# Attention with scores over three banks, the next maximum ahead of the normalisation, and modulation chunks in halves

**Trace summary.** One profiled execution on the slowest core, in us unless ns is written; L12 is line 12 of the kernel. 1 busy time (PEld: TensorE's weight loads), 2 busy tenths in 40 slices (PEclk: granted clock), 3 DMA queues, 4 the chain that ended last, 5 costly groups with the idle time before them and its releaser, 6 DMA issues.

```text
span 2397.7 us, 47495 instructions
## 1 busy us (share of the span) xinstructions
PE 2304.0 (96%) x19216; PEld 2064.4 (86%) x19216; DVE 1505.2 (63%) x2391; ACT 1047.8 (44%) x1635; POOL 299.2 (12%) x242
## 2 busy tenths in 40 slices
PE   7989999999998999899999999999999999999998
PEld 3858999999866899799898988999899988988997
DVE  3364566666545766666678454766766668565665
ACT  3254643543335533433455434433433464435333
POOL 0000000100000000000016327000000035345000
PEclk8999999999999999999999899999999998999999
DMA  7374544545355545355342224554444332225552
GB/s 293 127 280 174 214 173 184 184 164 179 114 212 199 204 184 184 130 188 185 108 168 104 80 72 166 208 184 184 169 186 180 122 123 71 90 85 198 185 184 104
DMA packets 65657, 392.27 MB, mean 164 GB/s; under 512 B 7280, under 2 KB 7536, under 8 KB 28272
## 3 DMA queue, kind: packets, MB, share of 16 engines
q1 hardware_dynamic: 64224, 383.81, 43.6%
q10 hardware_dynamic: 1008, 4.91, 0.5%
q0 software_dynamic: 288, 1.57, 0.2%
HBM read 389.22 MB, written 1.05 MB: 163 GB/s over the span
## 4 chain that ended last, share of the span: by engine, by line
PE 82%; DVE 7%; issue 4%; POOL 3%; ACT 3%; DMA 2%; SPq 0%; DVEq 0%; POOLq 0%; ACTq 0%
PE ps L2341 20%; PE ps L2343 10%; PE ps L2289 8%; PE ps L2290 8%; PE ps L2291 8%; PE ps L2295 3%; PE ps L2300 3%; PE ps L2296 3%; POOL t_lo L693 3%; PE ps L2426 2%; PE ps L2862 2%; PE ps L3003 1%; PE ps L2441 1%; DMA work<-in_wa 1%; DVE work L1593 1%
## 5 line engine op out<-in xcount | busy, mean ns | idle before, releaser
L2341 PE MATMUL ps<-h_parts,w_hi 128*128 128x512 f32 x2000 | 712.0, 398 | 1.0 <-DVE w_lo L1484 1.0
L2343 PE MATMUL ps<-h_parts,w_lo 128*128 128x256 f32 x2000 | 561.7, 281 | 0.0
L2341 PEld LDWEIGHTS ps<-h_parts,w_hi 128*128 128x128 f32 x2000 | 376.0, 188 | 88.6 <-DVE w_lo L1484 1.5
L2343 PEld LDWEIGHTS ps<-h_parts,w_lo 128*128 128x128 f32 x2000 | 378.0, 189 | 0.0
L1484 DVE TENSOR_TENSOR w_lo<-ring_a,w_hi 128x1024 fp32r<-128x1024 f32 x308 | 362.4, 1218 | 12.4 <-ACT w_hi L787 12.3
L2289 PE MATMUL ps<-hid_hi,d_hi 128*128 128x256 f32 x1232 | 349.0, 283 | 0.0
L2290 PE MATMUL ps<-hid_lo,d_hi 128*128 128x256 f32 x1232 | 348.8, 283 | 0.0
L2291 PE MATMUL ps<-hid_hi,d_lo 128*128 128x256 f32 x1232 | 348.6, 283 | 0.0
L820 ACT ACTIVATE sg<-sg 128x256 f32<-128x256 f32 x130 | 54.4, 418 | 649.8 <-DVE sg L1539 649.8
L787 ACT CAST w_hi<-ring_a 128x1024 fp32r<-128x1024 f32 x308 | 305.7, 1041 | 9.2 <-DMA ring_a<-in_wa 9.2
L1539 DVE TENSOR_REDUCE sg<-ps 128x256 f32<-128x512 f32 x130 | 89.8, 691 | 300.6 <-PE ps L2343 300.6
(11 more groups left out here) (394 smaller groups left out, 3850.5 us busy)
## 6 DMA issues: line engine op xcount, KB each, us to landing
ring_a<-in_wa SPq DMA_DIRECT2D x260, 1024.0 KB, 4.8
ring_d<-in_wd SPq DMA_DIRECT2D x154, 512.0 KB, 5.3
spares<-in_wa SPq DMA_DIRECT2D x14, 1024.0 KB, 6.2
ring_d<-in_wa SPq DMA_DIRECT2D x8, 1024.0 KB, 6.3
work<-in_wa SPq DMA_DIRECT2D x6, 1024.0 KB, 19.8
work<-in_small POOLq DMA_DIRECT2D x2, 768.0 KB, 4.7
c<-in_c ACTq DMA_DIRECT2D x1, 1045.0 KB, 6.8
x<-in_x ACTq DMA_DIRECT2D x1, 1024.0 KB, 12.7
```

The costliest lines, as they stand in the source:

```text
L2341: nc.tensor.matmul(out, w_hi[:, f % 2, part, k, :], h_parts[:, k], start=(k == 0), stop=False, skip_group_check=True)
L2343: mm = nc.tensor.matmul(out[:, 1, :], w_lo[:, f % 2, part, k, :], h_hi[:, k, :], start=False, stop=(k == KD - 1), skip_group_check=True)
```

**Starting point.**

| What | Before |
| --- | --- |
| median of 3 runs | 2396.1 us (2396.04 to 2401.4) |
| profiled execution: its time, its span | 2399.45 us, 2397.7 us |
| TensorE busy | 2304.0 us (96%) |
| VectorE busy | 1505.2 us (63%) |
| ScalarE busy | 1047.8 us (44%) |
| TensorE, 104 to 156 us (latent, layer 0) | 43.47 of 52 us |
| TensorE, 162 to 194 us (context, layer 0) | 27.11 of 32 us |
| TensorE, 690 to 745 us (latent, layer 1) | 48.01 of 55 us |

**Computes.**

```python
def windowed_gqa_with_context(q, k, v, kc, vc, sink):
    ...
    s_loc = jnp.where(valid[None, :, None, None], s_loc, NEG_INF)
    s_ctx = jnp.einsum('bnqkgd,bckd->bnkgqc', qb, kc).astype(jnp.float32) * scale
    logits = jnp.concatenate([s_loc, s_ctx, sink_column(sink, s_loc.shape[:-1])], axis=-1)
    p = jax.nn.softmax(logits, axis=-1)
    ...
    out = jnp.einsum('bnkgqj,bnjkd->bnqkgd', p_loc, vb) + jnp.einsum('bnkgqc,bckd->bnqkgd', p_ctx, vc)
    return out.reshape(B, S, ATTN_WIDTH)
...
    for i in range(DEPTH):
        mod_lat = jax.nn.silu(c) @ w_ada[i] + b_ada[i]
        mod_ctx = jax.nn.silu(c_ctx) @ w_ada[i] + b_ada[i]
```

**Patch.** The scores of consecutive heads go round banks 0, 1 and the one of banks 4 and 5 that the modulation does not use in this call, with four sets of the small columns instead of two. VectorE takes the maximum of a head before it normalises the head of the pair before. TensorE takes the heads one by one instead of by pairs, and does modulation chunks in halves: six halves in the first step, the rest over the seven others.

```diff
+ADA_AHEAD = 6
...
-        tiny = place(2, 8)
+        tiny = place(4, 8)
...
-            return range(first + count * w // PAIRS, first + count * (w + 1) // PAIRS)
+            upto = lambda n: 0 if n < 0 else ADA_AHEAD + (total - ADA_AHEAD) * n // (PAIRS - 1)
+            return [(first + i // 2, i % 2) for i in range(upto(w - 1), upto(w))]
...
+        def score_bank(l, which, s):
+
+            return (0, 1, 5 - ada_batch(l, which) % 2)[s % 3]
...
                 for w in range(PAIRS + 2):
-                    if w < PAIRS:
-                        for kv in range(2):
+                    for kv in range(2):
+                        if w < PAIRS:
                             exps(w, kv)
-                        for kv in range(2):
                             sinks(w, kv)
-                    if 1 <= w <= PAIRS:
-                        for kv in range(2):
+                        if 1 <= w <= PAIRS:
                             turned(w - 1, kv)
...
-                    if w < PAIRS:
-                        for kv in range(2):
+                    for kv in range(2):
+                        if w < PAIRS:
                             if which == 0:
                                 window(w, kv)
                             maximum(w, kv)
-                    if w < PAIRS:
-                        normalise(w, 0)
-                        normalise(w, 1)
-                    else:
-                        ada(ada_batch(l, which))
+                        if w:
+                            normalise(w - 1, kv)
+                ada(ada_batch(l, which))
...
-            def ada(g):
+            def ada(g, halves=(0, 1)):
...
-                for k in range(KD):
+                for k in range(halves[0] * STRIPS, (halves[-1] + 1) * STRIPS):
...
-                mm.then_inc(done, 1)
+                if 1 in halves:
+                    mm.then_inc(done, 1)
...
-                def scores(w):
-                    blk, j = w // 4, w % 4
-                    pe.wait_ge(at_exp, call * 16 + 2 * w)
-                    for kv in range(2):
...
+                def scores(w, kv):
+                    blk, j, s = w // 4, w % 4, 2 * w + kv
+                    if s == 2:
+                        pe.wait_ge(ada_free, ada_batch(l, which))
+                    if s >= 3:
+                        pe.wait_ge(at_exp, call * 16 + s - 2)
...
-                scores(0)
+                def modulation(some):
+                    for g, half in some:
+                        ada(g, (half,))
+
+                scores(0, 0)
+                scores(0, 1)
                 pe.wait_ge(fo_out, 2 * call + 2)
                 for w in range(PAIRS + 1):
+                    some = ada_halves(l, which, w) if w < PAIRS else []
+                    if w + 1 < PAIRS:
+                        scores(w + 1, 0)
                     if w:
-                        turn(w - 1)
-                    if w < PAIRS:
-                        for g in ada_steps(l, which, w):
-                            ada(g)
-                    else:
+                        turn(w - 1, 0)
+                    modulation(some[:1])
+                    if w:
+                        turn(w - 1, 1)
+                    ahead = 2 if w else 4
+                    modulation(some[1:ahead])
+                    if w + 1 < PAIRS:
+                        scores(w + 1, 1)
+                    modulation(some[ahead:])
+                    if w == PAIRS:
                         ada_turn(ada_batch(l, which))
-                    if w + 1 < PAIRS:
-                        scores(w + 1)
                     if w:
                         values(w - 1)
```

More of the change, by code:

```diff
@@ L475, in program, with ada_halves @@
             m += count // 2 if name not in ("out10", "out11") else 0
-        def ada_steps(l, which, w):
-            count = (ADA_STEP0, ADA_STEP1)[l]
+        def ada_halves(l, which, w):
+            total = 2 * (ADA_STEP0, ADA_STEP1)[l]
             first = ada_from[f"L{l}"] + which * ADA_STEP0
-            return range(first + count * w // PAIRS, first + count * (w + 1) // PAIRS)
+            upto = lambda n: 0 if n < 0 else ADA_AHEAD + (total - ADA_AHEAD) * n // (PAIRS - 1)
+            return [(first + i // 2, i % 2) for i in range(upto(w - 1), upto(w))]
         SPLIT_TILES = [2, 3, 4, 6, 7, 8, 9]
@@ L877, in exps @@
                         act.wait_ge(at_pn, g - 1)
-                    nc.scalar.activation(probs[:, kv, 0:n_keys], ps[:, kv, 0:n_keys], ACT.Exp, scale=HD ** -0.5,
-                                         bias=tiny[:, kv, 1:2], accum_out=tiny[:, kv, 2:3]).then_inc(at_exp, 1)
+                    s = 2 * w + kv
+                    nc.scalar.activation(probs[:, kv, 0:n_keys], ps[:, score_bank(l, which, s), 0:n_keys], ACT.Exp,
+                                         scale=HD ** -0.5, bias=tiny[:, s % 4, 1:2],
+                                         accum_out=tiny[:, s % 4, 2:3]).then_inc(at_exp, 1)
                 def sinks(w, kv):
-                    h = kv * 4 + w % 4
-                    nc.scalar.activation(tiny[:, kv, 3:4], vcol("sink", l * 8 + h), ACT.Exp,
-                                         bias=tiny[:, kv, 1:2]).then_inc(at_snk, 1)
+                    h, r = kv * 4 + w % 4, (2 * w + kv) % 4
+                    nc.scalar.activation(tiny[:, r, 3:4], vcol("sink", l * 8 + h), ACT.Exp,
+                                         bias=tiny[:, r, 1:2]).then_inc(at_snk, 1)
                 def turned(w, kv):
@@ L1581, in window @@
                     dve.wait_ge(at_sc, call * 16 + 2 * w + kv + 1)
-                    far = ps[:, kv, (1 - blk) * P:(2 - blk) * P]
+                    far = ps[:, score_bank(l, which, 2 * w + kv), (1 - blk) * P:(2 - blk) * P]
                     nc.vector.tensor_tensor(far, far, const1("win")[:, blk * P:(blk + 1) * P], ALU.add)\
@@ L1586, in maximum @@
                 def maximum(w, kv):
-                    g, at = call * 16 + 2 * w + kv, l * 8 + kv * 4 + w % 4
+                    s, at = 2 * w + kv, l * 8 + kv * 4 + w % 4
+                    g, r = call * 16 + s, s % 4
                     if which == 0:
@@ L1592, in maximum @@
                         dve.wait_ge(at_sc, g + 1)
-                    nc.vector.reduce_max(tiny[:, kv, 0:1], ps[:, kv, 0:n_keys], AX_X).then_inc(at_mx, 1)
+                    nc.vector.reduce_max(tiny[:, r, 0:1], ps[:, score_bank(l, which, s), 0:n_keys], AX_X)\
+                        .then_inc(at_mx, 1)
                     dve.wait_ge(at_mx, g + 1)
-                    nc.vector.tensor_scalar(tiny[:, kv, 1:2], tiny[:, kv, 0:1], -HD ** -0.5, negsink[:, at:at + 1],
+                    nc.vector.tensor_scalar(tiny[:, r, 1:2], tiny[:, r, 0:1], -HD ** -0.5, negsink[:, at:at + 1],
                                             ALU.mult, ALU.min).then_inc(at_nm, 1)
                 def normalise(w, kv):
-                    g, r = call * 16 + 2 * w + kv, kv
+                    g, r = call * 16 + 2 * w + kv, (2 * w + kv) % 4
                     dve.wait_ge(at_exp, g + 1)
@@ L1608, in normalise @@
                         dve.wait_ge(at_tr, g - 1)
-                    nc.vector.tensor_scalar(pn[:, r, 0:n_keys], probs[:, r, 0:n_keys], tiny[:, r, 5:6], None,
+                    nc.vector.tensor_scalar(pn[:, kv, 0:n_keys], probs[:, kv, 0:n_keys], tiny[:, r, 5:6], None,
                                             ALU.mult).then_inc(at_pn, 1)
@@ L2207, in ada @@
                     tiles, done = ring_a[:, c % 2], a_used
-                if i == 0 and b >= 2:
+                if i == 0 and b >= 2 and 0 in halves:
                     pe.wait_ge(ada_free, b - 1)
                 to = STRIP - 2 - 2 * i
-                for k in range(KD):
+                for k in range(halves[0] * STRIPS, (halves[-1] + 1) * STRIPS):
                     strip = slice(k % STRIPS * STRIP, (k % STRIPS + 1) * STRIP)
@@ L2562, in attention, with turn @@
                 pe.wait_ge(rope_out, l + 1)
-                def scores(w):
-                    blk, j = w // 4, w % 4
-                    pe.wait_ge(at_exp, call * 16 + 2 * w)
-                    for kv in range(2):
[L2568 to L2583, removed]
+                def scores(w, kv):
[4 more added lines that the diff above has]
+                        pe.wait_ge(at_exp, call * 16 + s - 2)
+                    half = slice(kv * HD, kv * HD + HD)
+                    q = qr[half, j, blk * P:(blk + 1) * P] if which == 0 else \
+                        raw[half, 1 + j, T + blk * P:T + (blk + 1) * P]
+                    nc.tensor.matmul(ps[:, score_bank(l, which, s), 0:n_keys], q, keys[half, :], start=True, stop=True)\
+                        .then_inc(at_sc, 1)
+                def turn(w, kv):
+                    g = call * 16 + 2 * w + kv
+                    pe.wait_ge(at_pn, g + 1)
+                    if g >= 2:
+                        pe.wait_ge(at_pt, g - 1)
+                    for b in range(n_keys // P):
```

(2 more changed lines are left out.)

**After the run.** The edit hardly moved the run time (+0.37%).

The changed kernel takes 2407.81 us (median of 8 runs, 2403.8 to 2409.4) against 2396.43 us of the kernel before (8 runs, 2396.04 to 2401.4): the ratio is 1.0037, with a 95% interval of 1.0028 to 1.0046. It is slower by some 9 to 11 us. The profiled execution took 2406.91 us, its span is 2405.1 us.

What follows compares the result with a forecast made beforehand. The prediction took TensorE's work in the attention to be on the path: 2396.1 us, less 11.4 of waits, plus 14.4 of added work, is 2399; with 1 us won at the first pairs, 2398 us, range 2389 to 2407.

Steps and rivals of the forecast that it cites:

- the outcome that was held likeliest: Whole kernel: within 0.3% of the old time, chance 0.60; faster by over 0.3% had 0.17, slower by over 0.3% 0.23.
- The waiting that is won: Attention passes: TensorE idles only before scores, waiting for both exponentials; up to 11.4 us to win, about 1 at first pairs.
- The scores apart: Attention passes: two heads' score products run side by side in different row halves; placed apart between transposes, they cannot.
- The price of it: Scores apart: 0.74 us more per pair (512 keys, 16 pairs), 0.32 us (256 keys, 8 pairs); together 14.4 us on TensorE.
- VectorE ... holds this ring together; the third bank and the maximum set ahead break the ring: Attention passes: VectorE takes the maximum, waits for the exponential, then normalises; breaking this ring frees up to 11.4 us.
- The strongest way to the other side: TensorE's waits before values and transposes, and the first pairs' fill, give back 8 us beyond 11.4, ending at about 2390 us.

**Why the prediction was right about the scores and short in size.**

The prediction put the changed kernel at 2398 us, some 2 us slower than before, with a range of 2389 to 2407. It took 2407.81 us, at the upper edge of that range, and the outcome that was held likeliest, a time within 0.3% of the old one (0.60), did not come: the ratio is 1.0037, with an interval of 1.0028 to 1.0046 whose lower end just reaches into it.

The main cause of the loss: the change takes TensorE's work in the attention apart into small pieces, above all the two heads' scores, and that costs more than the waiting it removes. A second cause is a ring of waits that the new order closed, through a subtraction that VectorE does at the front of each step. With only that subtraction moved to the end of the step, the kernel fell from 2407.81 to 2401.46 us. With the scores of six of every eight pairs put together again on top of that, it fell to 2386.46 us, by 15.0 us more, and was faster than the 2397.05 us of the kernel before measured beside it.

- *The waiting that is won.* The prediction said that up to 11.4 us of waiting before the scores, and about 1 us at the first pairs, would be won. TensorE's idle time in the three attention passes (latent and context of layer 0, latent of layer 1) fell by 12.3 us (20.96 to 8.67), and no score product waited for an exponential any more. That the two sums agree is partly luck. The prediction took TensorE to stand idle only before the scores; in the latent pass of layer 0 that was 5.0 of 8.44 us, and 2.4 us more stood before the values. And 17.8 us were to be had: with the subtraction moved, which opens the ring, the idle time is 3.17 us.
- *The scores apart.* The prediction said that the two heads' products run side by side in two halves of the rows and lose this when they are taken apart. That held: both heads' scores with 512 keys took 1.06 us together, and one head's alone 1.05. The Trainium skill (TensorE: Matmul & The Clock Gate, Part 3, on packing small matmuls) says that matmuls at different tile positions of the array run concurrently; the trace agrees with that.
- *The price of it, the first step that failed.* It was put at 0.74 us per pair with 512 keys and 0.32 us with 256, from the time that the columns take to flow, with 163 ns of pipeline depth paid once for both heads. The times from start to start give 2 x 1.05 - 1.06 = 1.04 us and 2 x 0.63 - 0.63 = 0.63 us. One head's scores take 1.05 us against 0.85 us of flow (2 x 0.426), so each of the two pieces pays some 0.2 us beyond its columns. The count was off the other way: the first pair of each pass stays together, so 14 and 7 pairs are parted and not 16 and 8. By these prices that is 19.0 us, an estimate, against the 14.4 us of the sum.
- *The other pieces, not in the sum at all.* The prediction added nothing for halves of modulation chunks or for transposes head by head. With the chunks whole again (and the subtraction moved) the kernel took 2397.66 us against 2401.46 us, 3.8 us less; half a chunk takes 0.57 us, a whole one 1.00. Transposes were not tried alone: 0.59 us per head against 1.02 us for both leaves 0.16 us a pair with 512 keys. So TensorE's busy time in the passes rose by 23.4 us and not by 14.4. Of the 22.0 us that are left of this with the subtraction moved (134.11 against 112.07), putting the scores together takes back 15.6 and whole chunks 3.4; no run shares out the other 3.0 us between the transposes and the one pair per pass whose scores still stood apart.
- *What a piece pays beyond its flow.* It is 0.14 us for half a chunk (2 x 0.57 - 1.00), 0.16 us for the transposes of a head and 0.20 us for its scores, and why is not shown. The Trainium skill (TensorEngine Tiling (Array Packing), Key Properties) says that a change of tiling mode drains TensorE. Scores, transposes, values and modulation each use another shape of the array (64*128, 128*128, 128*64 and 128*32 in the trace), so these figures would fit that; no run here separates it from a wait of the new instruction.
- *"VectorE ... holds this ring together; the third bank and the maximum set ahead break the ring".* The old ring did break, but a new one took its place in the context pass and in the first four pairs of layer 1, and the prediction had no term for it. There VectorE subtracts, at the front of each step, what ScalarE rounds behind an exponential and the copy of the last transposes. Before, these hung on normalisations that VectorE had done a whole step earlier. With the normalisation moved one step later they hang on the step that just ended, so the subtraction closes a ring: rounding, subtraction, two maxima and normalisations, exponential and sink, copy, rounding, 4.51 us a turn against 3.78 us per pair before. VectorE waited 12.5 us for the rounding in the context pass. With the subtraction at the end of the step the context pass fell from 44.52 to 39.95 us and layer 1 from 51.98 to 49.71, while the latent pass of layer 0, which has no such subtraction, stayed at 47.62.
- *The strongest way to the other side*, other waits of TensorE giving back 8 us more, was half open: the idle time could fall by some 5 us more than was counted, but the added work and the ring stood in the way. With the scores together and the subtraction moved the kernel did end at 2386.46 us.

The forecast of 2398 us was short by some 10 us, which is what the ring (6.3 us by the medians) and the halves of chunks (3.8 us) cost. That the rest of the sum came out is luck: with both taken out and the scores still apart the kernel took 2397.66 us, because the price of the scores was too low (14.4 us against some 19.0) and so was the waiting to be won (12.4 us against 17.7 of idle time there), and the two misses cancel.

**What to carry to other kernels.**

When work on a full engine is cut finer to fill its gaps, price every piece from the start of one to the start of the next in the trace, and check whether neighbours that are to be parted run side by side. When a stage is moved a step later in a software pipeline, go through everything else in that loop that waits for it through another engine: a subtraction that had not waited for anything at the front of the step closed a new ring here. Such faults hide each other: putting the scores together alone took the kernel from 2407.81 to 2414.0 us (part of it at a lower granted clock ahead of the attention), and with the subtraction moved first the same edit took it from 2401.46 to 2386.46 us.

**What was not expected of the hardware.**

Behind the context pass of the changed kernel the granted clock was 0.93 from 200.30 to 226 us, where the same output projection ran at 1.00 before; its first eight matmuls took 1.69 us instead of 1.18. The two levels are 2.4 and 1.2 GHz, so part of that stretch ran at the lower one. Ahead of it TensorE had stood idle in short gaps (0.23, 0.66, 0.22 and 0.66 us) at the end of the pass. The kernel before had gaps of 0.69, 0.15 and 0.65 us there and kept its clock, so what made it fall stays open. With the scores of both heads together and the subtraction left in place, the granted clock of the whole context pass was 0.90. It was 1.00 from 166 to 172 us, when TensorE was busy for 4.67 of 6 us, and 0.76 from 178 to 184 us.
